# Gathering expert rows as separate u and v transfers, all u tiles ahead of all v tiles

**Trace summary.** One profiled execution on the slowest core, in us unless ns is written; L12 is line 12 of the kernel. 1 busy time (PEld: TensorE's weight loads), 2 busy tenths in 40 slices (PEclk: granted clock), 3 DMA queues, 4 the chain that ended last, 5 costly groups with the idle time before them and its releaser, 6 DMA issues.

```text
span 615.7 us, 6151 instructions; the slowest of 8 cores (613.5 to 615.7 us)
## 1 busy us (share of the span) xinstructions
PE 452.8 (74%) x2464; PEld 203.9 (33%) x2464; DVE 221.8 (36%) x400; ACT 129.3 (21%) x223; POOL 86.1 (14%) x127
## 2 busy tenths in 40 slices
PE   1949998699998889776657555754786766676766
PEld 0626554256555455442112002222231212121211
DVE  3603312352234856464000001321953434333344
ACT  4403112331325544441000003001210101010101
POOL 2400122100101003011101003020121111111120
PEclk9878998889999999888657557565575555655555
DMA  8999999999999999999999999999999999999994
GB/s 235 335 344 343 334 331 344 339 344 339 328 342 340 342 327 348 334 336 335 347 341 342 323 341 341 338 352 347 339 344 336 343 340 341 341 346 334 351 333 161
DMA packets 25056, 204.71 MB, mean 333 GB/s; under 512 B 3102, under 2 KB 3520, under 8 KB 4420
## 3 DMA queue, kind: packets, MB, share of 16 engines
q0 software_dynamic: 12528, 121.64, 57.3%
q1 hardware_dynamic: 12500, 82.68, 40.3%
HBM read 204.05 MB, written 0.26 MB: 332 GB/s over the span
## 4 chain that ended last, share of the span: by engine, by line
DMA 66%; PE 22%; DVE 4%; issue 3%; SPq 2%; ACT 1%; POOLq 0%; POOL 0%; DVEq 0%; ACTq 0%
DMA w_slot<-in_weights 47%; DMA uv_slot<-in_experts,expert 16%; PE kv L1084 6%; DMA uv_slot<-in_experts,last_rows 3%; PE kv L1093 3%; PE mid L1404 3%; PE kv L1391 3%; PE side L1068 2%; PE kv L1068 1%; DVE w_lo L714 1%; ACT w_hi L497 1%; PE mid L1103 1%; DVE junk L1035 1%; SPq L347 1%; PE kv L1344 1%
## 5 line engine op out<-in xcount | busy, mean ns | idle before, releaser
L714 DVE TENSOR_TENSOR w_lo<-w_slot,w_hi 128x1024 fp32r<-128x1024 f32 x64 | 77.0, 1241 | 122.7 <-ACT w_hi L497 122.7
L1035 DVE CUSTOM_DVE_ANT_0 junk<-uv_slot,kv 128x1024 f32<-128x1024 f32 x64 | 75.6, 1219 | 116.9 <-DMA uv_slot<-in_experts,expert 88.8
L497 ACT ACTIVATE w_hi<-w_slot 128x1024 fp32r<-128x1024 f32 x64 | 65.3, 1051 | 123.4 <-DMA w_slot<-in_weights 121.1
L1084 PE MATMUL kv<-w_hi,tok_hi 128*128 128x512 f32 (+1 forms) x192 | 65.8, 425 | 7.9 <-ACT w_hi L497 7.8
L389 POOL DMA_DIRECT2D w_slot<-in_weights x52 | 28.0, 539 | 277.9 <-PE side L1068 81.9
L1084 PE MATMUL kv<-w_hi,tok_lo 128*128 128x512 f32 (+1 forms) x192 | 63.0, 411 | 0.0
L1404 PE MATMUL mid<-uv_slot,z 128*32 128x512 f32 x256 | 60.6, 1031 | 1.6 <-DMA uv_slot<-in_experts,last_rows 1.6
L1093 PE MATMUL kv<-w_lo,tok_hi 128*128 128x512 f32 (+1 forms) x192 | 57.9, 411 | 2.8 <-DVE w_lo L714 2.6
L1391 PE MATMUL kv<-xp,sel_high 96*128 96x512 f32 x64 | 37.5, 709 | 28.8 <-DVE dot L1035 28.8
L453 POOL DMA_INDIRECT uv_slot<-in_experts,expert x30 | 28.3, 943 | 166.9 <-PE mid L1404 125.3
L1391 PE MATMUL kv<-xp,sel_low 96*128 96x512 f32 x64 | 35.2, 670 | 22.1 <-DVE dot L1035 22.1
(11 more groups left out here) (232 smaller groups left out, 290.3 us busy)
## 6 DMA issues: line engine op xcount, KB each, us to landing
w_slot<-in_weights SPq DMA_DIRECT2D x76, 1024.0 KB, 20.8
w_slot<-in_weights POOLq DMA_DIRECT2D x52, 1024.0 KB, 18.0
hid<-in_hid SPq DMA_DIRECT2D x4, 544.0 KB, 10.9
uv_slot<-in_experts,expert POOLq DMA_INDIRECT x30, 24.4
out_h<-out_sb SPq DMA_DIRECT2D x1, 256.0 KB, 2.2
rpb<-in_rpb SPq DMA_DIRECT2D x1, 224.0 KB
subk<-in_subk SPq DMA_DIRECT2D x1, 128.0 KB
ident<-in_ident SPq DMA_DIRECT2D x1, 64.0 KB, 12.7
```

The source lines that it names most:

```text
L497: act.activation(w_hi[i % SPLITS][:], w_slot[n % RING][:, first:first + 1024], ACT.Copy).then_inc(ev["hi_ready"], 1)
L714: dve.tensor_tensor(w_lo[i % SPLITS][:], w_slot[n % RING][:, first:first + 1024], w_hi[i % SPLITS][:].bitcast(F32), ALU.subtract).then_inc ...
L1035: dve.tensor_tensor_reduce(junk[:, half], uv_of(i)[:, half], kv[:, half], 1.0, 0.0, ALU.mult, ALU.add, dot[:, i, b:b + 1]).then_inc(ev["do ...
L1084: ins = pe.matmul(kv[0:size, base + 512 * h:base + 512 * (h + 1)], tok[:, k, first:first + size], hi[:, 512 * h:512 * (h + 1)], start=k == ...
```

**Timings so far.**

| what | value |
|---|---|
| device time, median of 3 | 620.75 us (620.56 to 621.42) |
| span of the profiled execution, slowest core (core 4) | 615.7 us |
| spans of the eight cores | 613.5 to 615.7 us |
| moved by DMA on that core | 204.71 MB, mean 333 GB/s |
| PE busy | 452.8 us (74%) |
| DVE busy | 221.8 us (36%) |
| ACT busy | 129.3 us (21%) |
| DMA's share of the chain of waits that ended last | 66% |

**Task.**

```python
def peer_ffn(x, w_query, sub_keys, expert_u, expert_v):
    ...
        sc, ci = lax.top_k(cand, PEER_TOPK)          # 16 experts for each of 8 heads
        e = (jnp.take_along_axis(i1, ci // PEER_TOPK, axis=-1) * PEER_N_KEYS
             + jnp.take_along_axis(i2, ci % PEER_TOPK, axis=-1))
        g = jax.nn.softmax(sc, axis=-1)
        u = expert_u[e]                              # rows of 2048 float32
        v = expert_v[e]                              # rows of 2048 float32
        a = jax.nn.gelu(jnp.einsum('cd,chkd->chk', xc, u).astype(jnp.float32))
        return jnp.einsum('chk,chkd->cd', (g * a).astype(xc.dtype), v)
```

**Change tried.** The gather of a tile is split into a u gather and a v gather of 128 rows of 8 KB. The u rows go into a ring of 11 slots of 1 MB, three over the buffers of the weight cuts and eight over the weight ring. The v rows go into a ring of 5 slots of 1 MB, over tiles that are no longer used. GpSimd issues all 32 u gathers first and then the v gathers; PE does all spreads first and then all expert sums. The dot writes its product over the u rows in place. The `expert` indices become `u_rows` (2e) and `v_rows` (2e + 1). The very last v tile still comes in two halves. Some events are merged into fewer semaphores, in the same order of work. The diff, cut to its core:

```diff
-UV_RING = RING // 2 + 1
+U_RING = 11
+V_RING = 5
...
-SPLIT = 2
-WHOLE = TILES - SPLIT
+LEAD = TILES
...
-        uv_slot = [place(f"uv_slot{s}", [P, 2 * D], at=at_ring + s * 2 * D * 4) for s in range(UV_RING)]
+        u_slot = [place(f"u_slot{s}", [P, D], at=at_cuts + s * D * 4) for s in range(U_RING - RING)] \
+            + [place(f"u_slot{U_RING - RING + s}", [P, D], at=at_ring + s * D * 4) for s in range(RING)]
...
+            def gather_u(i):
+                if i % PAIRS == 0:
+                    pool.wait_ge(ev["idx_ready"], i // PAIRS + 1)
                 if i == 0:
                     pool.wait_ge(ev["cut_used"], len(CUTS))
-                elif i < UV_RING:
-                    pool.wait_ge(chunk_used, N_CHUNKS - RING + 2 * i)
-                else:
-                    pool.wait_ge(ev["uv_used"], i - UV_RING + 1)
-                if i < WHOLE:
-                    pool.indirect_dma_start(uv_of(i)[:], None, a["experts"],
-                                            bass.IndirectOffsetOnAxis(ap=expert[:, wave, u:u + 1], axis=0)) \
...
+                elif U_RING - RING <= i < U_RING:
+                    pool.wait_ge(chunk_used, N_CHUNKS - U_RING + 1 + i)
+                elif i >= U_RING:
+                    pool.wait_ge(ev["dot_done"], 2 * (i - U_RING) + 2)
+                pool.indirect_dma_start(u_slot[i % U_RING][:], None, half_rows,
+                                        bass.IndirectOffsetOnAxis(ap=u_rows[:, i:i + 1], axis=0)) \
+                    .then_inc(u_landed[i % U_RING], 16)
+            def v_slot_free(j):
+                if j % PAIRS == 0:
+                    pool.wait_ge(ev["v_idx_ready"], j // PAIRS + 1)
+                if j == 0:
+                    pool.wait_ge(ev["dot_done"], 2)
+                elif j >= V_RING:
+                    pool.wait_ge(ev["v_used"], j - V_RING + 1)
+            def gather_v(j):
+                v_slot_free(j)
+                pool.indirect_dma_start(v_slot[j % V_RING][:], None, half_rows,
+                                        bass.IndirectOffsetOnAxis(ap=v_rows[:, j:j + 1], axis=0)) \
+                    .then_inc(v_landed[j % V_RING], 16)
+            for i in range(LEAD):
+                gather_u(i)
+            for j in range(TILES - 1):
+                gather_v(j)
+                if j + LEAD < TILES:
+                    gather_u(j + LEAD)
...
-                dve.wait_ge(uv_landed[i % UV_RING], 16 * (i // UV_RING + 1))
+                dve.wait_ge(u_landed[i % U_RING], 16 * (i // U_RING + 1))
...
-                    dve.tensor_tensor_reduce(junk[:, half], uv_of(i)[:, half], kv[:, half], 1.0, 0.0,
+                    dve.tensor_tensor_reduce(u_slot[i % U_RING][:, half], u_slot[i % U_RING][:, half], kv[:, half], 1.0, 0.0,
...
             for i in range(1, WAVES * PAIRS):
                 spread(i)
-                expert_sum(i - 1)
+                if i >= LEAD:
+                    expert_sum(i - LEAD)
...
-            expert_sum(WAVES * PAIRS - 1)
+            for j in range(TILES - LEAD, TILES):
+                expert_sum(j)
```

More of the change, by code:

```diff
@@ L110 @@
 TURN = {name: n for n, name in enumerate(TURNS)}
-EVENTS = """consts_set hid_sq xg_ready tok_hi_ready tok_lo_ready tok_f_ready x_kept hi_ready lo_ready cut_used part_done part_copied ms_done diag_done ln_row rstd_ready neg_ready
+EVENTS = """consts_set hid_sq xg_ready tok_hi_ready tok_lo_ready tok_f_ready x_kept hi_ready lo_ready cut_used part_done part_copied ms_done diag_done rstd_ready neg_ready
 lam_dots lam_exp row_parts rows_wide rows_out near_wide near_out marks iota_set gain2_wide ones_row_set rows_zeroed qz_zeroed
[L114 to L120, removed]
+k_out q_out k_sq_ready q_sq_ready sums_of ln_of rstd_of k_normed q_scaled q_normed qz_ready
+s_neg p_exp p_inv p_normed pt_ready v_out
+pv_da_done o_da_sq o_da_scaled o_da_out
+kv_na_out kn_sq_ready kn_normed
+rpb_ready alibi_ready last_parts_ready sn_max sn_neg pn_exp pn_inv pn_normed pv_na_done o_na_out
+gate_exp gate_den gate_ready
+m_half m_other m_ready h2_ready x2g_ready ss2_ready ss2_done rstd2_ready
 q2_ready x2_ready x_hi_ready x_rest_ready x_lo_ready x_lo2_ready xp_pool xp_ready sel_ready
@@ L123 @@
 g_exp g_sum_ready g_inv_ready g_ready g_wide_ready g_spread z_zeroed
-bx_ready dot_done gelu_ready z_ready uv_used first_rows_done out_ready stored""".split()
+v_idx_ready bx_ready dot_done gelu_ready z_ready v_used first_rows_done out_ready stored""".split()
+NORMED = {"q": 1, "k": 2, "o_da": 3, "kn": 4}
+LN_OF = {"rows": 1, "q": 2, "k": 3, "o_da": 4, "kn": 5, "x2": 6}
 def block_kernel(nc, a, out):
@@ L148, in block_kernel @@
         w_lo = [place(f"w_lo{s}", [P, 1024], F32R) for s in range(SPLITS)]
-        uv_slot = [place(f"uv_slot{s}", [P, 2 * D], at=at_ring + s * 2 * D * 4) for s in range(UV_RING)]
-        assert at_ring + UV_RING * 2 * D * 4 <= cursor[0]
+        at_cuts = at_ring + RING * D * 4
+        u_slot = [place(f"u_slot{s}", [P, D], at=at_cuts + s * D * 4) for s in range(U_RING - RING)] \
+            + [place(f"u_slot{U_RING - RING + s}", [P, D], at=at_ring + s * D * 4) for s in range(RING)]
+        assert at_cuts + (U_RING - RING) * D * 4 <= cursor[0]
         at_tok = cursor[0]
@@ L155, in block_kernel @@
         tok_f = place("tok_f", [P, KC, 2, OWN])
-        junk = place("junk", [P, D], at=at_tok)
         xp = place("xp", [X_PARTS * OWN, D], F32R, at=at_tok + D * 4)
+        v_slot = [place(f"v_slot{s}", [P, D], at=at_tok + b * D * 4) for s, b in enumerate((2, 3, 0))]
+        assert at_tok + 4 * D * 4 <= cursor[0]
         at_hid = cursor[0]
@@ L183, in block_kernel @@
         e_wide, g_wide = place("e_wide", [P, WAVES, 2 * GROUPS, TOPK]), place("g_wide", [P, WAVES, 2 * GROUPS, TOPK])
+        v_slot.append(place("v_slot3", [P, D]))
         assert cursor[0] <= at_hid_end
@@ L196, in block_kernel @@
         expert_f = place("expert_f", [P, WAVES, TOPK])
-        expert = place("expert", [P, WAVES, PAIRS], U32)
+        u_rows, v_rows = place("u_rows", [P, TILES], U32), place("v_rows", [P, TILES], U32)
         gate_t = place("gate_t", [P, WAVES, PAIRS, 2])
-        last_rows = place("last_rows", [P, 2, SPLIT], U32)
         last_parts = place("last_parts", [P, 2], U32)
@@ L202, in block_kernel @@
         z = place("z", [P, Z_RING, 2 * OWN])
+        at_x2 = cursor[0]
         x2 = place("x2", [P, GC])
@@ L205, in block_kernel @@
         x_cut = [place(f"x_cut{n}", [P, GC], F32R) for n in range(X_PARTS)]
+        assert cursor[0] - at_x2 >= D * 4
+        v_slot.append(place("v_slot4", [P, D], at=at_x2))
         out_sb = place("out_sb", [P, GC])
@@ L274, in block_kernel @@
         pool_landed = [sem(f"pool_landed{s}") for s in range(RING // 2)]
-        uv_landed = [sem(f"uv_landed{s}") for s in range(UV_RING)]
-        v_landed = [sem(f"v_landed{s}") for s in range(SPLIT - 1)]
+        u_landed = [sem(f"u_landed{s}") for s in range(U_RING)]
+        v_landed = [sem(f"v_landed{s}") for s in range(V_RING)]
         part_landed = [sem(f"part_landed{b}") for b in range(2)]
@@ L302, in slot_free @@
                 eng.wait_ge(ev["lo_ready"], CUTS_UP_TO[n - RING])
-        def uv_of(i):
-            assert N_CHUNKS % RING == 0
-            return uv_slot[(i + UV_RING - 1) % UV_RING]
         def full(eng, name):
@@ L437, in _ @@
             half_rows = a["experts"].rearrange("n (b d) -> (n b) d", b=2)
[L438 to L442, removed]
+            quarter_rows = a["experts"].rearrange("n (b d) -> (n b) d", b=4)
+            def gather_u(i):
+                if i % PAIRS == 0:
+                    pool.wait_ge(ev["idx_ready"], i // PAIRS + 1)
                 if i == 0:
                     pool.wait_ge(ev["cut_used"], len(CUTS))
-                elif i < UV_RING:
-                    pool.wait_ge(chunk_used, N_CHUNKS - RING + 2 * i)
-                else:
-                    pool.wait_ge(ev["uv_used"], i - UV_RING + 1)
-                if i < WHOLE:
-                    pool.indirect_dma_start(uv_of(i)[:], None, a["experts"],
-                                            bass.IndirectOffsetOnAxis(ap=expert[:, wave, u:u + 1], axis=0)) \
[L455 to L466, removed]
+                elif U_RING - RING <= i < U_RING:
+                    pool.wait_ge(chunk_used, N_CHUNKS - U_RING + 1 + i)
+                elif i >= U_RING:
+                    pool.wait_ge(ev["dot_done"], 2 * (i - U_RING) + 2)
@@ L467, in _ @@
+            v_slot_free(TILES - 1)
             pool.wait_ge(ev["last_parts_ready"], 2)
             for b in range(2):
-                pool.indirect_dma_start(uv_of(TILES - 1)[:, D + b * D // 2:D + (b + 1) * D // 2], None, quarter_rows,
+                pool.indirect_dma_start(v_slot[(TILES - 1) % V_RING][:, b * D // 2:(b + 1) * D // 2], None, quarter_rows,
                                         bass.IndirectOffsetOnAxis(ap=last_parts[:, b:b + 1], axis=0)) \
@@ L477, in _, with rsqrt @@
             act.wait_ge(ev["consts_set"], 2)
```

(104 more changed lines are left out.)

**Outcome.** Change in run time: +0.45%.

| what | before | after |
|---|---|---|
| device time, median of 5 | 620.56 us (619.84 to 621.42) | 623.35 us (622.48 to 623.86) |
| ratio after / before, 95% interval | | 1.0045 (1.0033 to 1.0057) |
| span of the profiled execution, slowest core | 615.7 us | 621.6 us |
| packets on the gathers' queue | 12528 | 16848 |
| data moved | 204.71 MB | 204.72 MB |

What follows compares the result with a forecast made beforehand. The prediction took transfers to bound the kernel where the change acts, and summed 620.75 + 1.0 (rate) + 1.2 (bubble) - 0.9 (tail) = 622.0 us, 8 times in 10 between 618.5 and 627.

Steps and rivals of the forecast that it cites:

- The rate term: Gather stage: all gathers now in 8 KB rows; a quarter of a possible 4 us counted, +1.0 us.
- The bubble: Turn from u to v: sixth v gather waits for the first expert sum, a gap of 3 us or so, counted +1.2 us.
- the way out: In the u stage: denser PE may be granted the higher clock, which would leave no bubble.
- The tail: End of the kernel: the last dot no longer stands near the end, -0.9 us.

**Why the prediction was right.**

The cause. The kernel is bound by its transfers, and the change cuts each of 30 gathers of 128 rows of 16 KB into two of 8 KB. With that cut alone, in the old order, the kernel took 621.20 us; the changed kernel took 621.17 us on the same chip, and the kernel before 617.25 us. The transfer queues are 99% busy in the mean of the cores in all of them, but carry 336 GB/s in the gather stage where the kernel before, traced on another chip, carries 341.9. That everything is computed in another order adds or returns nothing beyond the 1 to 2 us that these runs can tell. Why the finer gather is slower on full queues, by the size of a row or by the number of rows and transfers, is not separated.

The forecast was 622.0 us, between 618.5 and 627, with slower as the likeliest outcome. Measured were 623.35 us and a ratio of 1.0045 (1.0033 to 1.0057). Direction and range held. That the sum came so close is in part luck: its terms were off in both directions, so they are judged one by one.

1. That the transfers bound the kernel, and that the rate, a bubble at the turn and the tail are all that can count: held. The DMA share is 0.99 in the gather stage before and after.
2. The rate term, +1.0 us, was mis-sized. It took a quarter of the 4 us that the difference between 335 GB/s for weights and 343 to 345 GB/s for experts was said to give, and named no ground for the quarter. The 4 us were low too: 67 MB at 335 in place of 343 to 345 GB/s are 4.7 to 5.8 us. Measured are 341.9 against 336.0 GB/s over 200 us, which is 3.5 us. The reason given, the row size, is not shown to be the whole one: with the 16 KB rows kept and 30 transfers of 16-byte rows added, the kernel lost 3.6 us (ratio 1.0056, 1.0043 to 1.007) for 0.06 MB.
3. The bubble, +1.2 us, came on some cores only. The forecast was a u tile every 2.8 us, the last dot near 527 us, the five v slots full by 528 and the sixth v gather near 529. On the slowest core of the changed kernel a u gather was issued every 2.75 us, the first expert sum began at 521.65, before the last dot had ended, the sixth gather was issued at 523.89, and the fifth v tile landed only at 532.23. The first sum came earlier than forecast and the fifth tile later, and both close the gap. TensorE's clock, which the forecast had as the way out, stayed at its lower level (0.50) until then. In another execution the slowest core did run short: there the fourth v tile had landed by 527.81, against 529.20 in the first, the sixth gather was issued at 524.72, and the DMA share fell to 0.31 between 524 and 526 us, about 2 us lost. The bubble is not the cause of the loss: with 16 slots for v in place of 5, so that no gather waits at the turn, the kernel was still 4.1 us behind the kernel before (622.53 against 618.42 us).
4. The tail, -0.9 us, did not come. The step was that the last two groups alone need 1 us after the last part lands, so that the rest of the 1.9 us was TensorE being late for the dots. After the change TensorE still ends 1.9 us after it sees the last part, and its last sixteen matmuls take 4.28 us against 4.37. They start at the landing of the last whole v tile in both kernels, which the dots did not hold up before either. TensorE is late there by its own matmuls: at 0.27 us each (4.28 / 16), the twelve ahead of the last four end 0.8 us after the last part is seen, by estimate.

With measured sizes the terms give 3.5 us for the rate, any dip at the turn included, and nothing for the tail. The changed kernel lost 2.7, 2.8 and 3.9 us in its three comparisons. In the two where the kernel before was at its slower 620.6 us the loss was smaller; why a chip that is slower with the large rows pays less for the small ones stays open.

How the Trainium skill reads here: its page "DMA: Bandwidth & Descriptors", in the section "Bandwidth", under "Measured (HBM→SBUF, 128 partitions, SWDGE, issued from GpSimd)", puts the floor of a 4 KB transfer at about 0.67 us for 64 packets, or 10.5 ns for each. An estimate by that page: 4320 more packets at 10.5 ns would be 45 us. The runs do not agree: the finer gather alone and the changed kernel, which both have these packets, lost 2.7 to 4.6 us, 0.6 to 1.1 ns for each. So on queues that are full the figure of a lone small transfer does not add up packet by packet.

**What to carry to other kernels.**

In this kernel, whose queues are always full, a finer cut of the transfers costs time though the bytes stay the same: splitting gathers whose halves lie side by side in memory cost 2.7 to 4.6 us of a gather stage of some 210 us, 1.3 to 2.2%. Before a split for the sake of order, ask whether the step it frees stands on the path; here the dots ended before the last transfer already. A full DMA share does not say that the rate is the best one: compare GB/s between stages. Such a comparison gave the direction here and not the size: the difference between weights and experts over 30 us promised 4.7 to 5.8 us, and 3.5 us came.

**What the runs showed of the hardware that was not expected.**

- Gathers that fill only 64 partitions, first the lower and then the upper half, move 218 GB/s on the slowest core at a DMA share of 1.01, and 220 to 248 on the others between 480 and 520 us, against 342 for 128 partitions, and the kernel took 725.11 us. The two halves, queued one behind the other, filled in for each other little or not at all. The page "SBUF — State Buffer" of the Trainium skill, section "Door 1: The DMA port swizzle (why `[64,N]` ≈ `[32,N]`)", has partitions 0 to 63 on 8 of 16 ports; half of its 436 GB/s is 218, an estimate that the slowest core meets and the others pass by up to 30.
- Thirty gathers of 16-byte rows, 0.06 MB in all, cost 3.6 us by the median in a kernel whose queues are full, with single runs between 621.09 and 624.88 us.
- When one core's queues ran short, the core beside it moved more: between 520 and 530 us of one execution of the changed kernel core 2 moved 262 GB/s and core 3 379, the other six 317 to 342. It is one case, and what the two share was not tested.
- One and the same kernel, the one before, had medians of 617.25, 618.42 and 620.68 us on three chips, with each median's own runs mostly within 1 us. Differences of half a per cent can only be read on one chip.
